# A wait on a GpSimd memset ahead of the first weight transfer in a hybrid attention layer

## The diff under test

SyncE waits until the semaphore `s_pad` is at 1 before it issues weight chunk 0. GpSimd raises it when its memset of `v_cmp`, the last of its opening instructions, is done. `x0`, the first token tile, is issued ahead of the wait; `w0 x1 w1 x2 ...` come behind it in the order of before. Nothing else is changed.

```diff
                 for word in LOADS:
                     n = int(word[1:])
+                    if word == "w0":
+
+                        sp.wait_ge(s_pad, 1)
                     if word[0] == "w":
                         load_chunk(n)
                         continue
```

## What the kernel has to compute

```python
def rmsnorm(x, g):
    y = x * lax.rsqrt(jnp.mean(x * x, axis=-1, keepdims=True) + RMS_EPS)
    return y * g

def hybrid_layer(xn, w_in, ...):
    proj = jnp.einsum('bsd,dc->bsc', xn, w_in)      # queries, keys, values, gates of both branches
    ...                                             # two attention branches, gates, merge
    return jnp.einsum('bsd,de->bse', merged, w_out)

def reference(x, norm_g, w_in, ..., final_g):
    h = x
    xn = rmsnorm(h, norm_g)
    h = h + hybrid_layer(xn, w_in, ...)
    return rmsnorm(h, final_g)
```

## Where the time went without the edit

| what | value |
| --- | --- |
| time, median of 3 runs | 318.11 us (318.04 to 319.49) |
| span of the profiled execution, slowest core (1) | 321.3 us |
| spans of the 8 cores | 319.1 to 321.3 us |
| PE (matmul) busy | 308.9 us, 96% |
| PEld (weight load) busy | 272.5 us, 85% |
| DVE (VectorE) busy | 222.1 us, 69% |
| ACT (ScalarE) busy | 204.5 us, 64% |
| POOL (GpSimd) busy | 42.7 us, 13% |
| mean transfer rate | 128 GB/s |
| mean granted TensorE clock, core 1 | 0.964 |

### Profiler output for the unedited kernel

One profiled execution on the slowest core, in us unless ns is written; L12 is line 12 of the kernel. 1 busy time (PEld: TensorE's weight loads), 2 busy tenths in 40 slices (PEclk: granted clock), 3 DMA queues, 4 the chain that ended last, 5 costly groups with the idle time before them and its releaser, 6 DMA issues.

```text
span 321.3 us, 4860 instructions; the slowest of 8 cores (319.1 to 321.3 us)
## 1 busy us (share of the span) xinstructions
PE 308.9 (96%) x1825; PEld 272.5 (85%) x1825; DVE 222.1 (69%) x407; ACT 204.5 (64%) x341; POOL 42.7 (13%) x38
## 2 busy tenths in 40 slices
PE   7799999999999999999999999999999999999992
PEld 5689988889988888887999998889989898787771
DVE  2789942649978868978697656666441467796993
ACT  4789656644554655956765567879381487897742
POOL 1020500000000001000000244310043000643400
PEclk9999889999999999999999999999998899988987
DMA  7858691200401340314321452422433306999801
GB/s 185 292 166 294 201 283 44 65 3 0 133 25 42 99 142 5 131 66 141 122 72 61 135 195 56 143 66 67 131 83 115 131 18 194 300 289 307 267 1 65
DMA packets 16360, 41.24 MB, mean 128 GB/s; under 512 B 1665, under 2 KB 7969, under 8 KB 16210
## 3 DMA queue, kind: packets, MB, share of 16 engines
q1 hardware_dynamic: 14832, 37.03, 37.2%
q0 software_dynamic: 1008, 2.83, 2.9%
q10 hardware_dynamic: 498, 1.09, 1.1%
HBM read 40.42 MB, written 0.52 MB: 127 GB/s over the span
## 4 chain that ended last, share of the span: by engine, by line
PE 83%; DVE 7%; ACT 5%; DMA 2%; issue 2%; SPq 0%; ACTq 0%; DVEq 0%
PE ps L572 20%; PE ps L574 20%; PE ps L573 20%; PE ps L782 6%; PE ps L751 6%; PE ps L739 3%; PE ps L738 3%; PE ps L592 2%; DMA raw<-in_w_chunks 2%; DVE wl L1034 1%; DVE kb L1054 1%; ACT ka L878 1%; PE ps L695 1%; DVE pt L1245 1%; ACT prob L992 0%
## 5 line engine op out<-in xcount | busy, mean ns | idle before, releaser
L572 PE MATMUL ps<-wh,xh 128*128 128x256 f32 (+1 forms) x224 | 71.5, 319 | 1.5 <-DVE xl L1185 0.7
L573 PE MATMUL ps<-wl,xh 128*128 128x256 f32 (+1 forms) x224 | 70.1, 313 | 0.0
L574 PE MATMUL ps<-wh,xl 128*128 128x256 f32 (+1 forms) x224 | 70.1, 313 | 0.0
L847 ACT ACTIVATE wh<-raw 128x1024 fp32r<-128x1024 f32 x48 | 49.8, 1054 | 15.9 <-PE ps L574 15.1
L572 PE MATMUL ps<-xh,wh 128*128 128x512 f32 (+2 forms) x136 | 53.3, 392 | 0.0
L574 PE MATMUL ps<-xh,wl 128*128 128x512 f32 (+2 forms) x136 | 52.1, 383 | 0.0
L573 PE MATMUL ps<-xl,wh 128*128 128x512 f32 (+2 forms) x136 | 52.0, 383 | 0.0
L1034 DVE TENSOR_TENSOR wl<-raw,wh 128x1024 fp32r<-128x1024 f32 x39 | 48.5, 1249 | 2.3 <-ACT wh L847 2.0
L572 PEld LDWEIGHTS ps<-wh,xh 128*128 128x128 f32 x224 | 43.4, 194 | 4.4 <-DVE xl L1185 0.9
L574 PEld LDWEIGHTS ps<-wh,xl 128*128 128x128 f32 x224 | 43.4, 194 | 2.3
L573 PEld LDWEIGHTS ps<-wl,xh 128*128 128x128 f32 x224 | 43.5, 194 | 1.9
(11 more groups left out here) (212 smaller groups left out, 490.0 us busy)
## 6 DMA issues: line engine op xcount, KB each, us to landing
raw<-in_w_chunks SPq DMA_DIRECT2D x50, 512.0 KB, 4.1
xt<-in_x SPq DMA_DIRECT2D x8, 512.0 KB, 5.4
over_h<-in_w_chunks SPq DMA_DIRECT2D x6, 512.0 KB, 6.9
over_l<-in_w_chunks SPq DMA_DIRECT2D x6, 512.0 KB, 7.4
w<-in_w POOLq DMA_DIRECT2D x1, 1024.0 KB, 9.8
table<-in_tab_slc POOLq DMA_DIRECT2D x1, 512.0 KB, 4.7
table<-in_tab_dil ACTq DMA_DIRECT2D x1, 512.0 KB, 3.5
x_own<-in_x POOLq DMA_DIRECT2D x1, 512.0 KB, 4.8
```

What stands on the lines that cost most here:

```text
L572: nc.tensor.matmul(dst, lh, rh, start=first, stop=False, skip_group_check=True)
L573: nc.tensor.matmul(dst, lh, rl, start=False, stop=False, skip_group_check=True)
L574: return nc.tensor.matmul(dst, ll, rh, start=False, stop=last, skip_group_check=True)
L847: nc.scalar.activation(high, given, ACT.Copy).then_inc(s_wh, 1)
```

## Timing with the edit

Run time stayed within half a per cent, up by 0.45%.

The kernel takes 319.89 us (median of 7 runs, 319.62 to 320.52) against 318.11 us (median of 7, 318.04 to 319.49). The ratio is 1.0045, with a 95% interval of 1.0029 to 1.0061: slower by about 1.4 us, and the medians lie 1.78 us apart.

The account below looks back on a forecast made before the run. The prediction took the start to be bound by a chain through memory transfers, with chunk 0's landing deciding. A slightly sooner landing, passed along the chain to the end, gave 318.11 - 0.3 = 317.8 us, range 316.8 to 319.0.

Parts of the forecast that it names:

- What bounds the start: At the kernel's start, ScalarE in program order idles 1.67 us for chunk 0; its landing decides, an earlier token tile brings nothing.
- Where the landing comes: Chunk 0's transfer: engines stay busy, 1.1 us delay against about 1.1 us token tile moved; lands within half a microsecond, bit sooner.
- The strongest way to slower: At chunk 0's transfer: one transfer alone does not fill the engines; chunk 0 and ScalarE's later steps come 1.1 us later, 319.2 us.

## Review

### Why the prediction was wrong

The prediction was 317.8 us, range 316.8 to 319.0, with 0.88 on no change over 0.5%. The time is 319.89 us, on the other side and outside the range. By the ratio of 1.0045 the likeliest class, within 0.5%, did hold, though barely (the medians lie 0.56% apart), but not the direction.

The main cause of the loss is that weight chunk 0 lands later, and ScalarE waits for it in program order. With five more filling matmuls on TensorE (matmuls whose result nobody reads) in both kernels, so that its clock seldom fell, the kernel with the wait took 319.20 us and the one without it 318.40 us: 0.75 us between their means (0.24 to 1.26). With the same wait put one transfer later, so that chunk 0 was issued at once and what stands behind it about half a microsecond late, the kernel took 318.29 us and the loss was gone. And over the 44 cores at full clock of seven traces a core's span was 307.7 us plus the start of ScalarE's cut of chunk 0, with a wait or without one. The late chunk costs a second time through TensorE's clock, as said below.

Point by point:

- What bounds the start. The prediction said that ScalarE, in order, stands idle for chunk 0 and that the landing of that chunk decides, not the first token tile. This held. In the trace after, core 1 took its token tile up at 4.96 us instead of 5.74 us and began the cut of chunk 0 at 8.74 us instead of 8.88 us: ScalarE only idled longer.
- Where the landing comes. This step failed. The prediction said that the transfer engines stay busy, that 1.1 us of delay is paid back by 1.1 us of token tile already moved, and that chunk 0 lands within half a microsecond of before, a bit sooner. The engines did not stay busy: from 2 to 4 us they were 0.75 busy in the mean of the eight cores after and 0.90 before, from 4 to 6 us 0.68 after and 1.02 before. The other traces agree: two more with this wait have 0.76 and 0.72 from 2 to 4 us and 0.85 and 0.88 from 4 to 6 us, three more with chunk 0 issued at 1.25 us have 0.86 to 0.88 and 0.94 to 1.04. Nor was the delay paid back by the token tile, which ScalarE took up 0.21 us earlier in the mean of the cores and not 1.1 us. ScalarE's cut of chunk 0 began at 8.75 us in the mean of the cores, 7.77 us before. The same figure was at hand before the change for all cores; only core 1 was read, the slowest in that trace and one of three that were late. On it nothing moved (8.88 to 8.74 us). Before, one core of each neighbouring pair had its chunk 0.9 to 1.9 us ahead of the other, and the loss was on these early cores: 6.81 to 7.70 us before, 8.54 to 9.07 us after on cores 0, 2, 4, 6 and 7.
- The strongest way to slower. One transfer alone does not fill the engines, the chunk lands later, 319.2 us: this mechanism is what happened. It had been put at 1.1 us for the landing and the time alike. ScalarE's cut began 0.98 us later in the mean of the cores, and with the extra filling matmuls a core at full clock was 0.89 us longer (0.57 to 1.21) and the time 0.75 us. Its 319.2 us lay outside the range that was stated.
- What was left out: TensorE's clock. TensorE turns the token tile and runs its filling matmuls as early as before or earlier, while its next work, the first projection, waits for what stands behind the cut of chunk 0. Its idle stretch ahead of that projection grew from at most 1.74 us to as much as 3.22 us; on core 0, where it went from 1.10 to 3.22 us, all of it is the later chunk. On three cores of the profiled execution the granted clock from 12 to 18 us was then 0.50 to 0.73. Over two sets of runs with the change 62 of 112 core spans had the lower mean clock that such cores show (0.993 or less), against 26 of 384 without it, and these cores were 1.0 and 1.2 us longer than the rest of the same kernels. Part of that is a chunk 0 that came later on them too: at the same start of the cut, in the traces, a core at low clock was 0.87 us longer. Since the time is that of the slowest core, it counts that the longest was one of them in 13 of 14 executions. With more filling matmuls it was rare (4 of 40) and the time 0.45 us less, with an interval of -0.09 to 0.98 that just includes nothing. The opposite test is firmer: without the wait, removing the four filling matmuls brought the clock down on 32 of 80 cores, and the kernel took 0.67 us more (0.18 to 1.16) than with nine of them.

Measured were 0.97 us (0.46 to 1.48) on the chip of the experiments and about 1.4 us on the first. The 0.75 us with the extra filling matmuls and the 0.45 us that they give back make 1.2 us, the distance from the change to the kernel without the wait that has them too; that one took 0.23 us less than the kernel before (-0.26 to 0.71), in which the clock falls on a few cores as well. How the loss divides on the slowest core can be estimated: take the 0.87 us off every core span at low clock, in the 14 executions of the change and in 48 of the kernel before. The longest core is then 0.53 us longer with the change (0.19 to 0.87), where as measured it is 0.95 us longer (0.62 to 1.28). By this estimate a little over half is the later landing itself and the rest, about 0.4 us, the clock. Both start from the late chunk.

What stays open is how the two cores of a pair share at the start. With a wait of 1.1 us both were late in two traces (within 0.1 to 0.7 us of each other), but in a third, with the extra filling matmuls, one core of three pairs was still 0.7 to 1.0 us ahead. A wait of 2.4 us made one later and left the other early, and that kernel took 319.17 us. No run here controls one core of a pair alone.

### What to carry to other kernels

A transfer that an engine waits for in program order is not one to delay: here 1.1 us of delay in its issue came back as 0.98 us in the start of the work, while about half a microsecond of delay for the transfers behind it cost nothing that could be told. When an engine's next work comes later, look at the idle stretch that opens ahead of it, as on TensorE it can cost clock besides the wait itself (0.87 us on each core that fell here). And where the time is that of the slowest of several cores, read the same row on all of them before a landing is priced.

### What the runs showed of the hardware

- Neighbouring cores seem to share something at the start: in all four traces in which chunk 0 was issued at 1.25 us, one core of every pair began its cut 0.9 to 2.1 us ahead of the other (6.88 and 8.81 us on cores 2 and 3 before). Which of the two is early changes from trace to trace. The Trainium skill, "HBM Reference", section "Specifications (TRN2)", says that the two cores of a domain share its bandwidth, which would agree; no run here had only one core of a pair at work.
- The length of the idle stretch did not decide alone whether the clock fell: in the trace after, core 1 fell after 2.29 us without work, core 4 stayed at 1.00 after 2.91 us. It can fall after TensorE has taken up work again: without the wait and without filling matmuls, core 1 ran its first matmuls at 0.28 us behind 2.05 us without work, and they took 0.42 us from 12.77 us on, 1.2 us after the first.
- Twice the delay of a transfer was not twice the cost: 319.20 us and 319.17 us with issues at 2.35 and 3.7 us, on two chips; the mean start of the cut of chunk 0 was 8.39 us in both traces.
